# Stacked queries and keys of the first two heads: made between projection strips instead of behind them

### Which function is being tuned?

```python
h = modulated_norm(x, norm_mix, shift1, scale1)
u = h @ w_in                                   # projection: Hyena | neighbourhood | differential | gates
da_q, da_k, da_v = jnp.split(u_da, 3, axis=-1) # 8 heads, two maps of width 32 each
k_all = jnp.concatenate([axial_rope(da_k), da_k_ctx], axis=1)
s = jnp.einsum('qbhid,bkhid->bhiqk', axial_rope(da_q), k_all) * scale
p = jax.nn.softmax(s, axis=-1)
a = p[:, :, 0] - lam * p[:, :, 1]
o = jnp.einsum('bhqk,bkhd->qbhd', a, v)
merged = g0 * (y_hy @ w_lift[0]) + g1 * (y_na @ w_lift[1]) + g2 * (y_da @ w_lift[2])   # g: sigmoids
mod = silu(c) @ w_ada + b_ada                  # shift, scale, gate of both norms
```

### What was edited?

The high parts of the keys of the first three stacks (heads 0 and 1, but for the last) and four of the eight zero groups are made by ScalarE between the strips n = 0 to 7; the queries, the last stack of keys and the other zero groups follow behind strip 7. The helper `stack_high` becomes `high_keys` and `high_queries`, `stack_low` becomes `low_keys` and `low_queries`, and each counts its own signal, in the order of the new list `STACKED`. VectorE makes the first low part of the keys behind strip 6, and mixes the others with the modulation products in a new order: two low parts of queries now stand behind product 5. For heads 2 to 7 only the order of the four instructions of a stack and the number of signals change.

```diff
--- before.py
+++ after.py
@@ -79,6 +79,8 @@
 MASK0 = [0, 2, 5, 8]
 
 DA_MAP, DA_COL = 640, 128
+STACKED = [("k", 0, 0), ("k", 0, 1), ("k", 1, 0), ("q", 0, 0), ("q", 0, 1), ("k", 1, 1), ("q", 1, 0), ("q", 1, 1)] + [
+    (s, h, m) for h in range(2, HEADS) for m in range(2) for s in "kq"]
 
 
 P_BADA, P_NMIX, P_NFFN, P_CW, P_CB, P_HB, P_END = 0, 48, 56, 64, 100, 112, 120
@@ -436,7 +438,7 @@
 
         per = {s.num: n for n, sems in (
             (1, (s_don,)), (2, (s_nv, s_modr, s_lamv, s_lame)), (4, (s_ss, s_rt, s_rd, s_rs)), (9, (s_o, s_x)), (33, (s_f, s_xf)), (18, (s_sq, s_ssa)),
-            (4, (s_yhi, s_yhy)), (5, (s_no,)), (10, (s_noT, s_nve, s_nyhi, s_yna)), (16, (s_dhi, s_dlo, s_nq)), (32, (s_rope,)),
+            (4, (s_yhi, s_yhy)), (5, (s_no,)), (10, (s_noT, s_nve, s_nyhi, s_yna)), (32, (s_dhi, s_dlo)), (16, (s_nq,)), (32, (s_rope,)),
             (8, (s_zeo, s_zb, s_zn, s_nqe, s_dqe, s_drope, s_macc, s_mhi, s_mg)),
             (10, (s_ztm, s_zt, s_z, s_y, s_inv)), (12, (s_u, s_uraw, s_uconv)), 
             (32, (s_t, s_hi, s_h)),
@@ -953,7 +955,7 @@
 
                     h, qb = divmod(n, NT)
                     if qb == 0:
-                        pe.wait_ge(s_dlo, nth(lay, s_dlo, 2 * h + 2))
+                        pe.wait_ge(s_dlo, nth(lay, s_dlo, 5 if h == 0 else 4 * h + 4))
                     if n >= 1:
                         pe.wait_ge(s_dp, nth(lay, s_dp, n))
                     else:
@@ -1419,22 +1421,24 @@
                     own = 2 * (h % 2) + m
                     return [slice(32 * ((own + i) % 4), 32 * ((own + i) % 4) + 32) for i in range(4)]
 
-                def stack_zero(h):
-
-                    for m in range(2):
-                        rest = quadrants(h, m)[3]
-                        for st in (dstq[h % 2][m], dstk[h % 2][m]):
-                            n = st.shape[1]
-                            A(st[rest, :], ones[rest, 0:1].broadcast_to([32, n]), ACT.Copy, scale=0.0)
-
-                def stack_high(h, m):
-
-                    own, second, third, _ = quadrants(h, m)
+                def stack_zero(st, h, m):
+
+                    rest = quadrants(h, m)[3]
+                    A(st[rest, :], ones[rest, 0:1].broadcast_to([32, st.shape[1]]), ACT.Copy, scale=0.0)
+
+                def high_queries(h, m):
+
+                    own, second, _, _ = quadrants(h, m)
+                    q = daq[own, h // 2, :]
+                    A(dstq[h % 2][m][second, :], q, ACT.Copy)
+                    A(dstq[h % 2][m][own, :], q, ACT.Copy).then_inc(s_dhi, 1)
+
+                def high_keys(h, m):
+
+                    own, _, third, _ = quadrants(h, m)
                     if h >= 2 and m == 0:
                         act.wait_ge(s_ds, nth(lay, s_ds, NT * (h - 1)))
-                    q, k = daq[own, h // 2, :], dak[own, h // 2, :]
-                    A(dstq[h % 2][m][own, :], q, ACT.Copy)
-                    A(dstq[h % 2][m][second, :], q, ACT.Copy)
+                    k = dak[own, h // 2, :]
                     A(dstk[h % 2][m][third, :], k, ACT.Copy)
                     A(dstk[h % 2][m][own, :], k, ACT.Copy).then_inc(s_dhi, 1)
 
@@ -1446,16 +1450,30 @@
                       scale=-DA_SCALE if n < 4 else 1.0).then_inc(s_dqe, 1)
                     if n in (4, 6):
                         ada_load(3, KD * lay + n // 2, (lay, 2 * KD + n // 2))
+                    if n < 3:
+                        stack_zero(dstk[n // 2][n % 2], n // 2, n % 2)
+                    elif n == 3:
+                        stack_zero(dstq[1][1], 1, 1)
+                    elif n == 4:
+                        act.wait_ge(s_ncache, nth(lay, s_ncache, 80))
+                    else:
+                        if n == 5:
+                            act.wait_ge(s_drope, nth(lay, s_drope, 5))
+                        high_keys((n - 5) // 2, (n - 5) % 2)
                 act.wait_ge(s_drope, nth(lay, s_drope, 8))
                 act.dma_start(a["new_da_k"][lay], dak[:, :, 0:C]).then_inc(s_ko, 16)
                 ada_load(3, KD * lay + 4, (lay, 2 * KD + 4))
-                act.wait_ge(s_ncache, nth(lay, s_ncache, 80))
-                for h in range(2):
-                    stack_zero(h)
-                    for m in range(2):
-                        stack_high(h, m)
-                    ada_load(3, KD * lay + 5 + h, (lay, 2 * KD + 5 + h))
-                ada_load(3, KD * lay + 7, (lay, 2 * KD + 7))
+                for m in range(2):
+                    stack_zero(dstq[0][m], 0, m)
+                    high_queries(0, m)
+                ada_load(3, KD * lay + 5, (lay, 2 * KD + 5))
+                stack_zero(dstk[1][1], 1, 1)
+                high_keys(1, 1)
+                stack_zero(dstq[1][0], 1, 0)
+                for m in range(2):
+                    high_queries(1, m)
+                for k in (6, 7):
+                    ada_load(3, KD * lay + k, (lay, 2 * KD + k))
                 act.wait_ge(s_nv, nth(lay, s_nv, 2))
                 for i in range(NT):
                     A(dav[:, i, :], PS[:, i, :], ACT.Copy).then_inc(s_nve, 1)
@@ -1513,7 +1531,8 @@
                     if n < 40:
                         da_exp(n, 1)
                     if NT <= n < 35 and n % NT in (1, 2):
-                        stack_high(n // NT + 1, n % NT - 1)
+                        high_keys(n // NT + 1, n % NT - 1)
+                        high_queries(n // NT + 1, n % NT - 1)
                     ready = halves_in(steps_before(n) + 2 * (steps_before(n + 1) - steps_before(n)) // 3)
                     for e in range(kept, ready):
                         early_sigmoid(e)
@@ -1992,13 +2011,23 @@
                 V.scalar_tensor_tensor(lamt[:, 68:69], lamt[:, 67:68], rep[:, R_LI:R_LI + 1], lamt[:, 66:67],
                                        ALU.subtract, ALU.subtract)
 
-                def stack_low(h, m):
+                def own_second_third(h, m):
 
                     own = 2 * (h % 2) + m
-                    own, second, third = (slice(32 * ((own + i) % 4), 32 * ((own + i) % 4) + 32) for i in range(3))
-                    dve.wait_ge(s_dhi, nth(lay, s_dhi, 2 * h + m + 1))
-                    V.tensor_tensor(dstq[h % 2][m][third, :], daq[own, h // 2, :], dstq[h % 2][m][own, :], ALU.subtract)
+                    return [slice(32 * ((own + i) % 4), 32 * ((own + i) % 4) + 32) for i in range(3)]
+
+                def low_keys(h, m):
+
+                    own, second, _ = own_second_third(h, m)
+                    dve.wait_ge(s_dhi, nth(lay, s_dhi, STACKED.index(("k", h, m)) + 1))
                     V.tensor_tensor(dstk[h % 2][m][second, :], dak[own, h // 2, :], dstk[h % 2][m][own, :],
+                                    ALU.subtract).then_inc(s_dlo, 1)
+
+                def low_queries(h, m):
+
+                    own, _, third = own_second_third(h, m)
+                    dve.wait_ge(s_dhi, nth(lay, s_dhi, STACKED.index(("q", h, m)) + 1))
+                    V.tensor_tensor(dstq[h % 2][m][third, :], daq[own, h // 2, :], dstq[h % 2][m][own, :],
                                     ALU.subtract).then_inc(s_dlo, 1)
 
                 if lay:
@@ -2018,11 +2047,19 @@
                         if n == 1:
                             dve.wait_ge(s_cond[2], 16 * (lay + 1))
                         ada_dot(3, KD * lay + n // 2, 2 * KD + n // 2)
-                for k in range(3, KD):
+                    if n >= 6:
+                        low_keys(0, n - 6)
+                ada_dot(3, KD * lay + 3, 2 * KD + 3)
+                low_keys(1, 0)
+                for m in range(2):
+                    low_queries(0, m)
+                ada_dot(3, KD * lay + 4, 2 * KD + 4)
+                low_keys(1, 1)
+                ada_dot(3, KD * lay + 5, 2 * KD + 5)
+                for m in range(2):
+                    low_queries(1, m)
+                for k in (6, 7):
                     ada_dot(3, KD * lay + k, 2 * KD + k)
-                    if k in (3, 4):
-                        for m in range(2):
-                            stack_low(k - 3, m)
 
                 def da_max(n):
                     p0, q = DA_COL + (0 if n % NT else 512), 2 * (n % 2)
@@ -2087,7 +2124,8 @@
                         early_merge(e)
                     kept = ready
                     if NT <= n < 35 and n % NT in (2, 3):
-                        stack_low(n // NT + 1, n % NT - 2)
+                        low_keys(n // NT + 1, n % NT - 2)
+                        low_queries(n // NT + 1, n % NT - 2)
                 da_out(39)
 
                 dve.drain()
```

### Where does the old version spend its time?

How to read it: one execution, slowest core, us unless ns; L and a number is a source line. 1 busy time by engine, 2 the same in 40 slices (tenths; PEclk the granted TensorE clock), 3 DMA queues, 4 the chain that set the end, 5 groups by cost and what they waited for, 6 DMA issues and landing times.

```text
span 2848.5 us, 42903 instructions
## 1 busy us (share of the span) xinstructions
PE 2664.7 (94%) x16712; PEld 2426.5 (85%) x16712; DVE 1980.3 (70%) x3018; ACT 943.1 (33%) x1873; POOL 1447.3 (51%) x620
## 2 busy tenths in 40 slices
PE   7959899999998999999998989998999998999998
PEld 2329687989988998999997869797988898999998
DVE  6676687676676558888777578567676566765866
ACT  3542112334553125242242112314554114332432
POOL 0436132274444774666665505065444675566654
PEclk9979999999999999999998999999999999999999
DMA  5423243131112423324222216033111331222222
GB/s 224 155 92 96 85 156 119 67 119 45 55 54 96 161 74 102 121 82 126 89 82 81 92 59 233 12 113 95 55 55 54 132 122 54 81 90 75 82 84 80
DMA packets 81590, 274.23 MB, mean 96 GB/s; under 512 B 9035, under 2 KB 15819, under 8 KB 79468
## 3 DMA queue, kind: packets, MB, share of 16 engines
q1 hardware_dynamic: 48124, 168.77, 19.2%
q10 hardware_dynamic: 33264, 102.72, 10.3%
HBM read 247.86 MB, written 23.59 MB: 95 GB/s over the span
## 4 chain that ended last, share of the span: by engine, by line
PE 64%; DVE 17%; DVEq 5%; issue 4%; ACT 4%; DMA 3%; POOLq 1%; POOL 1%; ACTq 0%; SPq 0%
PE PS L607 33%; PE PS L1084 8%; PE PS L945 6%; PE PS L993 3%; DMA wraw<-in_w_strips 2%; PE PS L668 2%; DVEq L2182 2%; PE PS L893 2%; DVE bsum L2183 2%; PE PS L617 1%; DVE adap L1709 1%; PE PS L813 1%; PE PS L877 1%; PE PS L829 1%; DVE dp L2045 1%
## 5 line engine op out<-in xcount | busy, mean ns | idle before, releaser
L575 POOL TENSOR_SCALAR whi<-wraw 128x1024 fp32r<-128x1024 f32 x188 | 551.7, 2935 | 923.1 <-PE PS L607 480.0
L577 POOL TENSOR_TENSOR wlo<-wraw,whi 128x1024 fp32r<-128x1024 f32 x212 | 557.3, 2629 | 89.1 <-ACT whi L1373 59.9
L1709 DVE CUSTOM_DVE_ANT_0 adap<-ada,cond 128x1024 f32<-128x1024 f32 x176 | 316.0, 1795 | 33.1 <-DMA ada<-in_w_ada 12.2
L607 PE MATMUL PS<-hhi,whi 128*128 128x320 f32 x1152 | 265.8, 312 | 11.9 <-POOL wlo L577 11.6
L607 PE MATMUL PS<-hlo,whi 128*128 128x320 f32 x1152 | 264.1, 310 | 0.0
L607 PE MATMUL PS<-hhi,wlo 128*128 128x320 f32 x1152 | 263.8, 310 | 0.0
L588 POOL TENSOR_TENSOR blo<-bsum,bhi 128x512 fp32r<-128x512 f32 x120 | 176.7, 1479 | 171.0 <-ACT bhi L1574 171.0
L2141 DVE SCALAR_TENSOR_TENSOR x<-PS,mod,x 128x128 f32<-128x128 f32 (+2 forms) x240 | 90.9, 434 | 176.4 <-PE PS L607 174.5
L607 PEld LDWEIGHTS PS<-hhi,whi 128*128 128x128 f32 x1152 | 193.7, 189 | 14.6 <-POOL wlo L577 12.9
L1084 PE MATMUL PS<-hhi,bhi 128*128 128x320 f32 x640 | 199.3, 311 | 3.5 <-DVE blo L2189 1.5
L1084 PE MATMUL PS<-hhi,blo 128*128 128x320 f32 x640 | 197.8, 309 | 0.0
(11 more groups left out here) (340 smaller groups left out, 7000.6 us busy)
## 6 DMA issues: line engine op xcount, KB each, us to landing
wraw<-in_w_strips SPq DMA_DIRECT2D x292, 512.0 KB, 3.6
ada<-in_w_ada ACTq DMA_DIRECT2D x80, 512.0 KB, 4.6
spectra<-hst ACTq DMA_DIRECT2D x48, 256.0 KB, 2.6
cond<-conds ACTq DMA_DIRECT2D x7, 1024.0 KB, 6.3
hld<-spectra ACTq DMA_DIRECT2D x8, 768.0 KB, 5.1
hld<-spectra ACTq DMA_DIRECT2D x12, 512.0 KB, 3.6
part<-hacc ACTq DMA_DIRECT2D x8, 640.0 KB, 4.3
macc<-part ACTq DMA_DIRECT2D x8, 640.0 KB, 4.1
```

Source lines behind the costliest of these rows:

```text
L575: nc.gpsimd.tensor_scalar(hi, raw, 1.0, None, ALU.mult)
L577: nc.gpsimd.tensor_tensor(lo, raw, hi, ALU.subtract).then_inc(w_split, 1)
L607: ins = pe.matmul(out[:, h, :], w[:, kt, :], mv[:, h * HALF:(h + 1) * HALF], start=start and m == 0, stop=stop and m == 2)
L1709: ins = V.tensor_tensor_reduce(adap[s][:, :], ada[s][j][:, :], cond[s][:, c, :], 1.0, 0.0, ALU.mult, ALU.add, mraw[:, 2 * m + c:2 * m + c ...
```

### How fast was the old version?

| what | before |
|---|---|
| time, median of 3 runs | 2854.18 us (2850.81 to 2856.85) |
| profiled execution, time and span | 2850.32 us, 2848.5 us |
| mean granted TensorE clock | 0.975 |
| PE (TensorE matmul) busy | 2664.7 us, 94% |
| DVE (VectorE) busy | 1980.3 us, 70% |
| ACT (ScalarE) busy | 943.1 us, 33% |
| POOL (GpSimd) busy | 1447.3 us, 51% |
| last strip of keys copied out by ACT, layer 1 | from 600.84 us |
| first gate matmul behind the value strips, layer 1 | from 630.17 us |

### Faster or slower?

Run time stayed within half a per cent, down by 0.29%.

The kernel after took 2844.97 us (median of 10 runs, 2838.97 to 2852.05) against 2853.42 us before (median of 10 runs), a ratio of 0.9971 with a 95% interval of 0.9959 to 0.9984: 8.3 us less, between 4.6 and 11.7 us. The profiled execution took 2846.14 us (before: 2850.32 us).

A forecast was written before the change was run, and what follows sets the result against it. The prediction took TensorE (busy 94%) to bound the kernel, with both waits at the turn to attention ending on VectorE. It summed 2854.2 - 7.4 - 1.5 = 2845.3 us and predicted 2845.5 us, range 2840.5 to 2851.

The forecast's parts named there:

- The gain is VectorE's, not the sum of the waits: Turn from projection to attention: the gain is VectorE's 3.7 us per layer, twice 7.4 us, not both TensorE waits added.
- the first step behind it: Before the first scores: product 5 ends over 5.3 us earlier, value copies run from 630.2 us, the first wait goes.
- VectorE ends 3.7 us earlier per layer: VectorE's chain before its attention maximum: ends about 3.7 us earlier per layer; second scores at about 639.5, not 643.23 us.
- The second term: VectorE's chain: one low part of keys, 0.95 us, moves into idle time between strips.
- the first term: VectorE's chain: 2.73 us of waiting for the first stack's high parts is taken out.
- one more meeting with a subtraction of GpSimd: VectorE's shifted operations, per layer: one stretched about 2 us; with longer low clock leaves 2855 us; slower given 0.04.
- One wait in place of two gives back 1.5 us of clock: Matmuls behind the waits before first and second scores: a single wait returns perhaps 1.5 us lost to lower granted clock.

### Why was the prediction right in its sum, and where its steps were off?

The main cause of the gain: VectorE's chain between the last strip of keys and its first attention maximum became 2.97 us shorter in layer 1 (41.01 to 38.04 us) and 2.95 us in layer 2, and TensorE's second scores follow it exactly (42.39 to 39.42 us in layer 1). The times are counted from ScalarE's copy of the last strip of keys, and the turn from the projection to attention is called the seam. That chain, and not the waits that the profile shows on TensorE, sets the pace there. With only modulation product 5 moved ahead of four low parts, the first wait of 3.4 us vanished and the kernel took 2854.76 us against 2854.6 us, with a single wait of 7.2 us. With VectorE's products cut so that its maximum came 3.12 us earlier, the second scores came 3.12 us earlier too.

- **The gain is VectorE's, not the sum of the waits** was forecast, and holds. So does the first step behind it: product 5 ends earlier (at 25.6 instead of 33.3 us after the copy of the last key strip), the value copies start with the end of the projection, and the wait before the first scores goes.
- **VectorE ends 3.7 us earlier per layer** was too much: 2.97 us. The sum was 2.73 us of waiting plus 0.95 us for one low part of keys moved between the strips. The second term is sound: with that low part put back behind the strips the first maximum came 0.98 us later. What was left out is the first term's price. In the new order VectorE's operations of this stretch are held up by GpSimd for 13.1 us instead of 12.4 us (measured length less the length of the same operation alone, summed over layer 1), so 2.73 + 0.95 - 0.7 = 3.0 us is left. I had named one more meeting with a subtraction of GpSimd, at 2 us, as the way to a slower kernel, and put nothing into the sum. No such meeting came: five subtractions each hold up one VectorE operation before and after. The hold-ups grew by some 0.3 us in these five and by 0.3 us where GpSimd rounds the high parts, which meets four VectorE operations after and three before. No run isolates the 2.73 us; the account rests on the lengths read from the trace. The Trainium skill, page "SBUF — State Buffer", section "SBUF: two separate sides", says that VectorE and GpSimd share a pair of ports under an exclusive lock, and that whichever starts first keeps it for its whole instruction. The trace agrees: of two operations that started 0.03 us and 0.10 us apart the later one was the longer in each case (3.05 instead of 0.89 us; 3.03 instead of 2.40 us).
- **One wait in place of two gives back 1.5 us of clock** failed: nothing came back. The stretch behind the second wait took 14.27 us in both layers together before and 15.00 us after, at a granted clock of 0.74 and 0.60 before, 0.64 and 0.62 after. The 0.7 us between them can't be put down to the change: with the old seam, in a kernel changed only in the later heads, the stretch took 15.11 us, and with the new seam and the old order in those heads 14.81 us. The reasoning missed that the slow steps behind the first wait cost nothing before, because in layer 1 they ended 2.3 us ahead of the second scores, which waited for VectorE; what costs time is the clock behind the last wait of the seam, and that wait grew (2.3 and 3.8 to 4.7 and 4.9 us). In the run with the products cut TensorE waited 1.65 us there, the clock stayed at 1.00 in both layers and the stretch took 5.16 us in layer 1. So 2.3 us of clock per layer was there to be had. A short wait alone doesn't promise it: at the 36th attention step (n = 35) in layer 1 a wait of 1.61 us of the kernel after was followed by a granted clock of 0.76 over two steps, a wait of 1.57 us of the kernel before by 1.00. Right behind the wait of 4.7 us, from 644 to 648 us in layer 1 of the kernel after (window, us, busy time and number of PE, PEld, DVE, ACT, POOL, granted clock, DMA share, GB/s):

```profile
644.00:648.00 4.00, 4.00 (x17) 3.96 (x16) 1.72 (x2) 1.43 (x4) 0.00 (x0) 0.50 0.00 0
```

  The Trainium skill, page "TensorE: Matmul & The Clock Gate", Part 1, names two states of this clock, 1.2 and 2.4 GHz. By that a mean of 0.64 is a mixture of both, and this stretch of the kernel after agrees with the lower one throughout.
- **Not foreseen: the order of keys and queries in the later heads.** I took the regrouping there as free of effect and gave it no term. Over the five attention steps from n = 20 to n = 25 it took 32.36 us before and 31.06 and 31.04 us after. With queries put back ahead of keys it took 32.37 and 32.35 us; with keys first as the only change to the kernel before, 31.04 us. The order moves which of two operations starts first, one of VectorE or a subtraction of GpSimd, and all 1.3 us stand in one step (n = 24, 8.12 instead of 6.82 us). Elsewhere the kernel after loses part of it, so that from n = 2 to n = 35 it wins 0.84 us in layer 1 and 0.53 us in layer 2.

The sum came out near (8.9 us forecast, 8.3 us measured, 4.6 to 11.7) by luck in part, because errors in its terms ran against terms that it did not have. Forecast were 7.4 us from VectorE and 1.5 us from the clock. The traces show 5.9 us from VectorE's chain, none from the clock, and 1.4 us in the later heads; with the 0.7 us by which the clock differed in these two executions this makes the 6.6 us at n = 35. The 1.5 us won just behind it in layer 2 were not foreseen either: there too VectorE's operation starts ahead of GpSimd's subtraction instead of behind it and takes 0.89 instead of 2.94 us. Between all this and 8.3 us lies less than the interval allows to tell. What causes the 0.36 us lost from n = 30 to n = 35 is open too: it stands in every run that has two signals for each stack and in none with one, but those are also the runs with the new order at the seam, and no run changed one without the other.

### What carries over to other kernels?

A wait on the busiest engine is worth removing only if nothing else holds that engine a few instructions later: follow the engine that releases the last wait of the seam, and price the change by how much that engine's own chain shortens. Where VectorE and GpSimd both read two operands from SBUF, count the meetings and their lengths before and after a reordering: a swap of two like instructions moved one attention step by 1.3 us here, while removing a whole wait of 3.4 us gained nothing. If a wait can't be removed whole, look at the granted clock behind it before claiming a return, and in more than one execution: the same seam differed by 0.8 us.

### What was new about the hardware?

- One GpSimd subtraction (128x1024, 2.4 to 3.4 us) costs the VectorE operation that starts just behind it about 2.1 us: 0.95 becomes 3.03 to 3.06 us, 0.89 becomes 3.05 us. A lead of 0.03 or 0.10 us decides which engine pays, and the outcome repeats in both layers and in every run with the same order (the stretch from n = 20 to n = 25 takes 32.34 to 32.37 us with queries first and 31.04 to 31.07 us with keys first).
- A wait of TensorE of 4.7 to 4.9 us was followed by matmuls at a granted clock of 0.50 and cost another 2.3 to 2.4 us; after a wait of 1.65 us with products cut short the clock stayed at 1.00. Elsewhere a wait of 1.61 us was followed by 0.76, which cost 3.0 us over two attention steps (14.12 instead of 11.13 us), and one of 1.57 us in the same place of the kernel before by 1.00. After waits of about 3.8 to 7.2 us the stretch behind the wait took between 6.26 and 7.74 us, with no order by length: behind 5.7 us it took 6.77 us, and with the same wait of 7.18 us the two layers of one run took 7.64 and 6.26 us.
